# Dividing the tokens of a dense tile 346 + 174 between two products instead of 260 + 260

## The edit

Each dense tile's tokens are divided at column 346 instead of 260. The first bank gets 346 columns and the second 174. All readers of the banks follow: ScalarE copies 346 columns of the first bank, VectorE 174 of the second, and the gating product of the feed-forward, one instruction over both banks before, becomes one for each bank, as their widths differ.

```diff
+CUT = 2 * TOK // 3
+PARTS = [(0, slice(0, CUT), CUT), (1, slice(CUT, TOK), TOK - CUT)]
...
-                        for h, cols in HALVES:
-                            out = ps[:, b + h, 0:HALF]
+                        for h, cols, width in PARTS:
+                            out = ps[:, b + h, 0:width]
                             mmul(out, wh, hi[:, k, cols], start=(k == 0), stop=False)
                             mmul(out, wh, lo[:, k, cols], start=False, stop=False)
                             last = mmul(out, wl, hi[:, k, cols], start=False, stop=(ci == len(chunks) - 1 and k == k1 - 1))
...
-                        for h, cols in HALVES:
-                            mmul(ps[:, b + h, 0:HALF], wh, hi[:, k, cols], start=(k == 0), stop=False)
-                            mmul(ps[:, b + h, 0:HALF], wl, hi[:, k, cols], start=False, stop=False)
+                        for h, cols, width in PARTS:
+                            mmul(ps[:, b + h, 0:width], wh, hi[:, k, cols], start=(k == 0), stop=False)
+                            mmul(ps[:, b + h, 0:width], wl, hi[:, k, cols], start=False, stop=False)
...
-                        for h, cols in HALVES:
-                            last = mmul(ps[:, b + h, 0:HALF], wh, lo[:, k, cols], start=False, stop=(k == KB - 1))
+                        for h, cols, width in PARTS:
+                            last = mmul(ps[:, b + h, 0:width], wh, lo[:, k, cols], start=False, stop=(k == KB - 1))
...
-                    A(dst, ps[:, 2 * (n % 3), 0:HALF], ACT.Copy).then_inc(S["evac_a"], 1)
+                    A(dst, ps[:, 2 * (n % 3), 0:CUT], ACT.Copy).then_inc(S["evac_a"], 1)
...
-                    v.tensor_copy(dst, ps[:, 2 * (n % 3) + 1, 0:HALF]).then_inc(S["evac_v"], 1)
+                    v.tensor_copy(dst, ps[:, 2 * (n % 3) + 1, 0:TOK - CUT]).then_inc(S["evac_v"], 1)
...
-                    for h in range(2):
-                        o.go(A(gx[:, i % 2, 2 + h * HALF:2 + (h + 1) * HALF], ps[:, 2 * (n % 3) + h, 0:HALF], ACT.Copy))
+                    for h, cols, width in PARTS:
+                        o.go(A(gx[:, i % 2, 2 + cols.start:2 + cols.stop], ps[:, 2 * (n % 3) + h, 0:width], ACT.Copy))
...
-                    o.do(v.tensor_tensor(halves(hf[:, i, :]), halves(cv[:, i % 2, :]), bank2(2 * (n % 3)), MUL))
+                    for h, cols, width in PARTS:
+                        o.go(v.tensor_tensor(hf[:, i, cols], cv[:, i % 2, cols], ps[:, 2 * (n % 3) + h, 0:width], MUL))
+                    o.settle()
```

More of the change, by code:

```diff
@@ L1395, in _ @@
                     if m < NT:
-                        evac(nsa[:, m, 0:HALF])
+                        evac(nsa[:, m, 0:CUT])
                     elif m == NT:
                         act.wait_ge(S["w_used"], tile_done(m))
-                        for h, cols in HALVES:
-                            o.go(A(gate_rows[0:24, cols], ps[0:24, 2 * (m % 3) + h, 0:HALF], ACT.Tanh, scale=0.5))
+                        for h, cols, width in PARTS:
+                            o.go(A(gate_rows[0:24, cols], ps[0:24, 2 * (m % 3) + h, 0:width], ACT.Tanh, scale=0.5))
                         o.tell(S["gate_sg"])
@@ L1404, in _ @@
                     else:
-                        evac(pr[:, m - NT - 1, 1:1 + HALF])
+                        evac(pr[:, m - NT - 1, 1:1 + CUT])
                         beside(m - NT - 1)
@@ L1586, in _ @@
                         split_w(C_OUT + m + 2)
-                    evac(hf[:, m, 0:HALF])
+                    evac(hf[:, m, 0:CUT])
                     if m:
@@ L1620, in _ @@
                     split_w(*(C_DOWN + 3 * m + i for i in (2, 3, 4)))
-                    evac(hm[:, m, 0:HALF])
+                    evac(hm[:, m, 0:CUT])
                     if m:
@@ L1756, in _ @@
                     if m < NT:
-                        evac(nsa[:, m, HALF:TOK])
+                        evac(nsa[:, m, CUT:TOK])
                     elif m == NT:
@@ L1761, in _ @@
                     else:
-                        evac(pr[:, m - NT - 1, 1 + HALF:1 + TOK])
+                        evac(pr[:, m - NT - 1, 1 + CUT:1 + TOK])
                         beside(m - NT - 1)
@@ L2186, in _ @@
                         split_w(C_OUT + m + 2)
-                    evac(hf[:, m, HALF:TOK])
+                    evac(hf[:, m, CUT:TOK])
                 def add_normed(src, g):
@@ L2239, in _ @@
                     split_w(*(C_DOWN + 3 * m + i for i in (2, 3, 4)))
-                    evac(hm[:, m, HALF:TOK])
+                    evac(hm[:, m, CUT:TOK])
                 norm_inv(4)
```

## The program it belongs to

```python
def layer_step(x, pos, nsa_fn, shift_prev, wkv_prev, conv_prev, lp):
    h = rms_norm(x, lp["norm_mix_pre"])
    proj = h @ lp["w_in"]                       # 1024 -> 3096
    q, kv_rows, win_rows, gates = nsa_project(proj[..., :NSA_PROJ], pos)
    o_nsa, win_state = nsa_fn(q, kv_rows, win_rows, gates)
    o_rwkv, shift_new, wkv_new = rwkv_time_mix(proj[..., NSA_PROJ:], shift_prev, wkv_prev, lp)
    mixed = jnp.concatenate([o_nsa.astype(x.dtype), o_rwkv.astype(x.dtype)], axis=-1) @ lp["w_out"]
    x = x + rms_norm(mixed, lp["norm_mix_post"])
    f, conv_new = conv_ffn(rms_norm(x, lp["norm_ffn_pre"]), conv_prev, lp)   # 1024 -> 5632 -> 1024
    x = x + rms_norm(f, lp["norm_ffn_post"])
    return x, kv_rows, win_state, wkv_new, shift_new, conv_new
```

## Where the time went without the edit

| | before |
|---|---|
| time, median of 2 runs | 2156.74 us |
| span of the profiled execution | 2160.4 us |
| PE busy | 1962.7 us (91%), 22324 products |
| PE weight loads busy | 1809.6 us (84%), 22324 loads |
| DVE busy | 1231.5 us (57%) |
| ACT busy | 702.5 us (33%) |
| chain that ended last | PE 64%, DVE 28%, issue 3% |

### Its profile

The page is one execution under the profiler, slowest core; times in us unless marked ns, Lnnn a source line. Parts: engine busy times, 40 slices in busy tenths (PEclk is TensorE's granted clock), DMA queues, the critical chain, the costliest instruction groups (busy, mean ns, idle before and its releaser), DMA issues.

```text
span 2160.4 us, 53488 instructions
## 1 busy us (share of the span) xinstructions
PE 1962.7 (91%) x22324; PEld 1809.6 (84%) x22324; DVE 1231.5 (57%) x2034; ACT 702.5 (33%) x1294; POOL 49.3 (2%) x137
## 2 busy tenths in 40 slices
PE   5999999888897999999679999999888889999995
PEld 5999887766696999999669988877667879999995
DVE  3254788888736444452333457888887264444423
ACT  3222334333433323242133124243334332232421
POOL 0000000000000110100000000000000000011000
PEclk9999899999997999999879998999999989999998
DMA  4224533243321222323132255231432212323232
GB/s 182 89 83 155 147 121 99 61 135 88 108 81 42 96 91 90 97 84 95 53 133 90 78 170 168 83 115 50 139 101 83 82 50 92 95 88 98 80 102 78
DMA packets 155835, 214.36 MB, mean 99 GB/s; under 512 B 21569, under 2 KB 121410, under 8 KB 153922
## 3 DMA queue, kind: packets, MB, share of 16 engines
q1 hardware_dynamic: 133250, 200.24, 29.5%
q10 hardware_dynamic: 22336, 10.62, 1.7%
HBM read 202.57 MB, written 16.59 MB: 101 GB/s over the span
## 4 chain that ended last, share of the span: by engine, by line
PE 64%; DVE 28%; issue 3%; ACT 2%; DMA 1%; SPq 1%; DVEq 0%; ACTq 0%; another core or an unknown queue 0%
PE ps L825 17%; PE ps L827 17%; PE ps L826 17%; DVE arena L2006 2%; PE ps L1177 2%; DVE arena L2015 2%; DVE hf_lo L1701 1%; DVE arena L1783 1%; DVE arena L1967 1%; DVE nsa L1943 1%; DVE arena L1920 1%; PE ps L844 1%; DVE ps L2005 1%; DVE nsa L1948 1%; PE ps L845 1%
## 5 line engine op out<-in xcount | busy, mean ns | idle before, releaser
L1694 DVE TENSOR_TENSOR ring_lo<-ring,ring_hi 128x1024 fp32r<-128x1024 f32 x202 | 247.4, 1225 | 681.2 <-ACT ring_hi L1335 680.9
L825 PE MATMUL ps<-hm_hi,ring_hi 128*128 128x260 f32 x1600 | 456.9, 286 | 9.7 <-DVE hm_lo L1701 4.9
L827 PE MATMUL ps<-hm_hi,ring_lo 128*128 128x260 f32 x1600 | 455.2, 285 | 0.0
L826 PE MATMUL ps<-hm_lo,ring_hi 128*128 128x260 f32 x1600 | 453.9, 284 | 0.0
L1335 ACT ACTIVATE ring_hi<-ring 128x1024 fp32r<-128x1024 f32 x202 | 213.8, 1059 | 677.1 <-PE ps L827 618.9
L825 PEld LDWEIGHTS ps<-hm_hi,ring_hi 128*128 128x128 f32 x1600 | 304.6, 190 | 12.8 <-issue 7.6
L826 PEld LDWEIGHTS ps<-hm_lo,ring_hi 128*128 128x128 f32 x1600 | 304.5, 190 | 0.0
L827 PEld LDWEIGHTS ps<-hm_hi,ring_lo 128*128 128x128 f32 x1600 | 304.4, 190 | 0.0
L825 PE MATMUL ps<-in_hi,ring_hi 128*128 128x260 f32 x736 | 212.9, 289 | 4.5 <-DVE ring_lo L1694 4.5
L825 PE MATMUL ps<-hf_hi,ring_hi 128*128 128x260 f32 x704 | 201.7, 287 | 9.5 <-DVE hf_lo L1701 8.2
L827 PE MATMUL ps<-in_hi,ring_lo 128*128 128x260 f32 x736 | 209.2, 284 | 0.0
(11 more groups left out here) (398 smaller groups left out, 3359.2 us busy)
## 6 DMA issues: line engine op xcount, KB each, us to landing
ring<-in_w SPq DMA_DIRECT2D x202, 512.0 KB, 3.5
extra<-in_kv_cmp SPq DMA_DIRECT2D x96, 128.0 KB
arena<-in_kv_cmp SPq DMA_DIRECT2D x80, 128.0 KB, 2.2
slot<-in_kv_cmp SPq DMA_DIRECT2D x80, 128.0 KB, 3.0
out_win_old<-in_win SPq DMA_DIRECT2D x16, 511.0 KB, 4.6
arena<-in_k_sel SPq DMA_DIRECT2D x72, 64.0 KB, 2.0
extra<-in_k_sel SPq DMA_DIRECT2D x72, 64.0 KB
slot<-in_v_sel SPq DMA_DIRECT2D x72, 64.0 KB, 2.1
```

The costliest lines, as they stand in the source:

```text
L825: mmul(out, wh, hi[:, k, cols], start=(k == 0), stop=False)
L826: mmul(out, wh, lo[:, k, cols], start=False, stop=False)
L827: last = mmul(out, wl, hi[:, k, cols], start=False, stop=(ci == len(chunks) - 1 and k == k1 - 1))
L1694: v.tensor_tensor(ring_lo[:, n % RING, :], r, ring_hi[:, n % RING_HI, :], SUB).then_inc(S["w_lo"], 1)
```

## Measured

New time over old: 1.0724, so slower.

The kernel takes 2315.62 us (median of 2 runs, 2312.35 to 2318.89) against 2156.74 us: the ratio is 1.0724, with a 95% interval of 1.07 to 1.0748. That is +159 us.

A forecast was written before the change was run, and what follows sets the result against it. The prediction took TensorE to bound the dense stages; 27 ns more for each of 4752 pairs gave +128 us, less a few us in PE's waits, making 2280 us, 8 times in 10 between 2225 and 2330.

The forecast's parts named there:

- the hand-over to ScalarE and VectorE: Dense stages: copying tiles as 346 and 174 columns, with the gating product in two, stays hidden behind PE.
- The load from a foreign row: Plain float32 products of 66 columns take 110 ns each, read as the cost of loading a 128x128 weight block.
- The sum: Dense pairs: wide product 155 ns plus narrow 110 ns, 265 against 238 ns; over 4752 pairs +128 us.
- What was to be given back: A few us of the +128 us vanish where PE waits for split weights anyway.
- Loads that hide under the wide products: Dense stages: rounded operands' loads run deeper ahead, so narrow products' loads hide; not slower, 2157 us; chance of same 0.06.
- the worse case: Narrow rounded products handled in two records of at least 110 ns: 4752 times 110 ns more, 2800 us or more; one in seven.

## Looking back

### Why the prediction was right

**The main cause.** The change adds no product and no column, yet costs 159 us, because a product of 174 columns is too short to cover the load of 128 weight columns that runs beside it. By its columns a narrow product takes 80 ns and a wide one 157 ns, but behind narrow products the loads start only every 110 ns. So a wide and a narrow product take 271 ns where two of 260 columns took 238 ns. 33 ns for each of 4752 pairs would be 157 us; summed over the whole trace, the dense products took 150 us more. It is shown by halving the load: with the same cut, but 64 of 128 weight columns loaded in 7464 of the 9504 products, the kernel took 2193.32 us instead of 2315.62; with the cut at 260 the same short loads gave 2152.41 us, against 2158.86 us with full ones. In the trace of the short loads with the uneven cut, six products took 710 ns with short loads and 820 ns with full ones.

**Where it acts.** The prediction said that the dense stages are bound by TensorE and that the hand-over to ScalarE and VectorE stays hidden. Right: PE's busy time grew by 156.3 us and the span by 156.7 us, while DVE's and ACT's busy times moved by -4.5 and +6.0 us. With the cut at 260, the gating in two instructions and short loads, the kernel was no slower than before. With the uneven cut and short loads it lost most of the cost although the hand-over stayed uneven.

**The load from a foreign row.** The price of a load was read before the change from products that it does not touch: 66 columns on plain float32, 110 ns each. Right in kind: in the trace after, loads behind narrow products start 110 ns apart. That those 110 ns were the price of the load, and not of the 66 columns, is borne out by products of 8 columns with a block of the same size, in the kernel before (duration in ns, least/median/most; first and last start, us; form):

```profile
L1266 PE MATMUL ps<-cst,smp x8: 256/256/277, 431.3 to 432.1; 128*128 128x8 f32 x8
```

Eight of them start within 0.8 us, about 114 ns apart, with about an eighth of the columns. The Trainium skill, page "TensorE: Matmul & The Clock Gate", section "LDWEIGHTS (loading the stationary operand)", puts a load in ns at the number of weight columns divided by 1.2, by which 128 columns take an estimated 107 ns. The trace agrees, with its 110 ns.

**The size.** The cost of a pair was put too low. The sum had 155 ns for the wide product and 110 ns for the narrow one, 265 ns a pair, and 271 ns were measured. By the run with short loads the wide product takes 157 ns by its columns, which leaves 114 ns. By the starts of the loads it is 110 ns behind a narrow product and (813 - 330) / 3 = 161 ns behind a wide one. So where the last 4 ns arise stays open. Of the pairs +128 us was expected and 150 us came; that is 22 of the 36 us between the predicted 2280 us and 2315.62 us. The edge is also not as sharp as "the longer of the two counts", with 110 ns for the load: with 300 + 220 columns (2206.63 us) a pair took 249 ns, and with 268 + 252 (2169.1 us) 241 ns, where such an edge has 247 and 238.

**What was to be given back.** A few us (2156.74 + 128 is 5 us more than 2280) were to vanish in PE's waits for the remainders of the weights, which VectorE makes. Nearly nothing did: the waits of PE, before and after (what waited on what: us, times, longest):

```profile
PE ps L825 <- DVE ring_lo L1694: 10.5, 6, 2.4
```

```profile
PE ps L827 <- DVE ring_lo L1696: 9.2, 4, 2.4
```

Only 1.3 us went.

**The ways it might have ended otherwise.** Loads that hide under the wide products did not come: where a wide and a narrow product alternate, each takes 137 ns on average, as much as where three wide and three narrow ones follow each other (813 / 6 = 136 ns). So one narrow product between wide ones is not helped by them. Nor was each narrow rounded product carried out as two, the worse case that was put near 2800 us: after the change there are 22324 products in the trace, as before, and 80 ns for 174 columns with a short load is the wide one's pace per column (157 ns for 346).

**What is left.** The long stage of each layer, in which attention, the recurrence and the sample group run and which the change does not touch, grew by 2 to 4 us: from the last dense product before it to the first one after it, 407.8 to 410.0 us in the first layer and 409.0 to 412.6 us in the second. The sum had nothing for that. The chain after has a landing of 5.15 us in it that the chain before has not in the first layer; in the second layer, the chain before has one of 4.01 us and the chain after one of 5.43 us:

```profile
215.23 5.15 DMA slot<-in_kv_cmp
...
1365.61 5.43 DMA slot<-in_kv_cmp
```

Whether the loads of cache pages land later because of the change was not tried.

### What to carry to other kernels

On TensorE count the weight load as a second clock beside the columns: with a load before every product, a product here cost about the longer of its columns' time and its load's, so columns moved from one product to another are only neutral while the smaller one still covers a load. With 128 float32 weight columns that all but held at 260 columns here and was lost, bit by bit, below. When columns are to be divided, divide them evenly (to use one load for several products was not tried here); and look for the price of the load in any product of the profile that has few columns and the same weight block.

### What was not expected

The loss does not set in at one width. Against the 238 ns of two products of 260 columns, a wide and a narrow one together cost 3 ns more at 268 + 252, 11 ns at 300 + 220 and 33 ns at 346 + 174. With a load of 64 columns, on the other hand, 174 columns took 80 ns, so nothing of that load showed.
